# Attention divided behind the values with sums from TensorE, two-tile residual and centring steps, and more held weights at the end

### What does this kernel compute?

```python
def layer_one_tail(x, y):                      # first block, in words of this text
    return x + gate * rms_norm(y, post_norm_gain)

# second block
x = layer_norm(alpha * x + even_or_odd_mixer(x), ln_g[l, 0], ln_b[l, 0])
x = layer_norm(alpha * x + conv_ffn(x), ln_g[l, 1], ln_b[l, 1])

# dilated_mixture: three branches with log-sum-exp weights, which equals one softmax over their joined keys
wts = jax.nn.softmax(jnp.stack(lses), axis=0)
return jnp.einsum('pbsh,pbshd->bshd', wts.astype(outs[0].dtype), jnp.stack(outs))

# mla_attention: 8 heads, causal, 512 keys
p = jax.nn.softmax(s, axis=-1).astype(v.dtype)
return jnp.einsum('bhqk,bkhd->bqhd', p, v)
```

### What does the change do?

The eight joined units and the sixteen plain ones become `deferred`. Their exponentials are transposed undivided; for each block of keys a second matmul with ones over the same columns puts the sum beside the values in the bank; VectorE takes the reciprocal and writes the divided result (ScalarE's eviction and its accumulated sum go). The plain units use two banks in turn. The gate of the first block is applied by ScalarE as the scale of the eviction, so that the residual steps are plain products and sums of two tiles. Centring reads the mean from its bank, two tiles at a time. The last projection holds four tiles of weights, with places of their own for the last three.

```diff
 # TensorE, values of a unit
-                    if u["n"]:
-                        pe.wait_ge(at_mixed, u["n"])
+                    if u["left_before"]:
+                        pe.wait_ge(*u["left_before"])
...
-                            ins = mm(out, v, probs, start=(i < 2), stop=(i >= last))
+                            ins = mm(out, v, probs, start=(i < 2), stop=(i >= last and not u["deferred"]),
+                                     skip_group_check=u["deferred"])
+                            if u["deferred"]:
+                                total = PS[64 * b:64 * b + 64, u["values_bank"], B:2 * B]
+                                ins = mm(total, ONES_128[0:v.shape[0], 0:64], probs, start=False, stop=(i >= last), skip_group_check=True)
 # ScalarE
+                    if u["deferred"]:
+                        fn(x, x, ACT.Exp, bias=UNIT_MAX[u["n"] % 3][:, at:at + 1], scale=-1.0).then_inc(at_exp, 1)
+                        return
                     fn(x, x, ACT.Exp, bias=UNIT_MAX[u["n"] % 3][:, at:at + 1], scale=-1.0,
                         accum_out=UNIT_DEN[u["n"] % 3][:, at:at + 1]).then_inc(at_exp, 1)
...
                 def mixed(u):
+                    if u["deferred"]:
+                        return
...
                 for i in range(n + 5):
-                    if 0 <= i - 5 < n:
-                        mixed(units[i - 5])
-                    if even and i == 13:
-                        squares()
...
+                        if x == 0 and 0 <= i - 5 < n:
+                            mixed(units[i - 5])
 # VectorE
+                def divided(u):
+                    dve.wait_ge(at_values, u["done"])
+                    if u["divided"] > 1:
+                        dve.wait_ge(at_divided, u["divided"] - 1)
+                    bank = PS[:, u["values_bank"], :]
+                    nc.vector.reciprocal(TOTALS, bank[:, B:2 * B]).then_inc(me.signals(dve_step), 1)
+                    dve.wait_ge(*me.last)
+                    stt(u["dst"], bank[:, 0:B], 1 / 128, TOTALS, ALU.mult, ALU.mult).then_inc(me.signals(at_divided), 1)
...
-                    if i >= 2:
+                    if 0 <= i - 2 < n and not units[i - 2]["deferred"]:
                         normalise(units[i - 2])
+                    if 0 <= i - 5 < n and units[i - 5]["deferred"]:
+                        divided(units[i - 5])
 # residual of the first block
+PRENORM, EVEN_IN = ((0, 2), (2, 2), (4, 2), (6, 1), (7, 1)), ((0, 1), (1, 1), (2, 2), (4, 2), (6, 2))
-                return [feat(w, 128 * n, src, z(n), nk=nk, n=n) for n in range(KD)]
+                return [feat(w, 128 * n, src, z(n), nk=nk, n=n, scale=GB[:, n:n + 1]) for n in range(KD)]
+            def added(k, n):
+                tiles, root = slice(k, k + n), RS.unsqueeze(1).broadcast_to([P, n, T])
+                dve.wait_ge(*me.last)
+                tt(Z[:, tiles, :], Z[:, tiles, :], root, ALU.mult).then_inc(me.signals(dve_step), 1)
+                dve.wait_ge(*me.last)
+                tt(X[:, tiles, :], X[:, tiles, :], Z[:, tiles, :], ALU.add).then_inc(me.signals(normed, n), n)
-                    for k in range(KD):
-                        dve.wait_ge(*me.last)
-                        stt(z(k), z(k), GB[:, k:k + 1], RS, ALU.mult, ALU.mult).then_inc(me.signals(dve_step), 1)
-                        dve.wait_ge(*me.last)
-                        tt(X[:, k, :], X[:, k, :], z(k), ALU.add).then_inc(me.signals(normed), 1)
+                    for k, n in PRENORM:
+                        added(k, n)
 # layer norm
             def centred(k):
                 dve.wait_ge(*me.last)
-                tt(X[:, k, :], X[:, k, :], MEAN, ALU.subtract).then_inc(me.signals(dve_step), 1)
+                tt(X[:, k:k + 2, :], X[:, k:k + 2, :], MEAN_PS.unsqueeze(1).broadcast_to([P, 2, T]), ALU.subtract) \
+                    .then_inc(me.signals(dve_step), 1)
             def normalised(n):
+                for k in range(0, KD, 2):
+                    for i in (k, k + 1):
                         dve.wait_ge(*me.last)
+                        stt(X[:, i, :], X[:, i, :], LNG[:, n, i:i + 1], RS, ALU.mult, ALU.mult) \
                             .then_inc(me.signals(normed), 1)
+                    low(k, X[:, k, :], LNB[:, n, k:k + 1])
+                    if k == 0:
                         weights(at_split[0] + 3)
+                    if k + 2 < KD:
+                        centred(k + 2)
+                    low(k + 1, X[:, k + 1, :], LNB[:, n, k + 1:k + 2])
...
-                        nc.vector.tensor_copy(MEAN, MEAN_PS).then_inc(me.signals(dve_step), 1)
-                        for k in range(N_CENTRED):
-                            centred(k)
+                        centred(0)
                         rstd_known()
 # last projection
-        HELD = 3
+        HELD = 4
-                            pair, turn = (2, turn) if third else (3, turn) if s == "last" and last else (turn, 1 - turn)
+                            if s == "last" and i >= NF - 3:
+                                pair = 3 + i - (NF - 3)
+                                freed[pair] = (w_used, held)
+                            else:
+                                pair, turn = (2, turn) if third else (turn, 1 - turn)
```

More of the change, by code:

```diff
@@ L117, in __init__, with signals @@
         self.first = self.depth = self.base = 0
-    def signals(self, sem):
-        self.given[id(sem)] = self.given.get(id(sem), 0) + 1
+    def signals(self, sem, n=1):
+        self.given[id(sem)] = self.given.get(id(sem), 0) + n
         self.last = (sem, self.given[id(sem)])
@@ L178, in build @@
             halves.append(nc.alloc_sbuf_tensor_at(f"WTHIRD{at}", [P, 8, P], F32R, offset=ends["BIAS"] + at))
-            halves.append(nc.alloc_sbuf_tensor_at(f"WLAST{at}", [P, 8, P], F32R, offset=ends["E"] + 6 * TILE + at))
+            for i, place in enumerate((ends["E"] + 6 * TILE, ends["X"], ends["X"] + 4 * TILE)):
+                halves.append(nc.alloc_sbuf_tensor_at(f"WLAST{i}{at}", [P, 8, P], F32R, offset=place + at))
         MROPE = sb("MROPE", [2, T])
@@ L250, in build @@
         GATES = SMALL[:, 860:956]
+        TOTALS = SMALL[:, 704:832]
         SQ4, RSUB = Z[:, 8:12, :], Z[:, 30, :]
@@ L254, in build @@
         SQS, XSUM, SQSUM, MEAN2 = STAT[:, 0:2, :], STAT[:, 2, :], STAT[:, 3, :], STAT[:, 4, :]
-        MEAN = STAT[:, 3, :]
         SQM2 = STAT[:, 2:5:2, :]
@@ L331, in build @@
         acc_ready, acc_free_act, acc_free_dve = sem("acc_ready"), sem("acc_free_act"), sem("acc_free_dve")
-        at_scores, at_scaled, at_exp, at_probs, at_turned, at_turn_free, at_values, at_mixed = (
-            sem(f"at_{n}") for n in ("scores", "scaled", "exp", "probs", "turned", "turn_free", "values", "mixed"))
+        at_scores, at_scaled, at_exp, at_probs, at_turned, at_turn_free, at_values, at_mixed, at_divided = (
+            sem(f"at_{n}") for n in ("scores", "scaled", "exp", "probs", "turned", "turn_free", "values", "mixed", "divided"))
         sq_ready, sq_used, rstd_ready, normed = sem("sq_ready"), sem("sq_used"), sem("rstd_ready"), sem("normed")
@@ L353, in build @@
         gla_summed, gla_kept = sem("gla_summed"), sem("gla_kept")
+        gate_known = sem("gate_known")
         conv_ready, gelu_ready, cmp_ready = sem("conv_ready"), sem("gelu_ready"), sem("cmp_ready")
@@ L596, in unit @@
             return dict(groups=groups, turns=turns, values=values, dst=dst, scale=scale, joint=joint, diff=diff, gates=gates,
-                        late=late, width=c, side=side, n_main=n_main, softmaxes=softmaxes)
+                        deferred=not diff and gates is None, late=late, width=c, side=side, n_main=n_main, softmaxes=softmaxes)
         def group(q, k, n, bias, side=False):
@@ L705, in count_units @@
             n_unit = n_score = n_scaled = n_exp = n_prob = n_value = 0
-            mains, sides, filled = [], [], {}
+            n_divided = n_mixed = 0
+            mains, sides, filled, left = [], [], {}, {4: None, 7: None}
             for u in UNITS["even_mix"] + UNITS["odd_mix"]:
@@ L719, in count_units @@
                 n_exp += len(u["softmaxes"])
-                n_prob += len(u["softmaxes"]) if not u["diff"] else 4
+                n_prob += 4 if u["diff"] else 0 if u["deferred"] else len(u["softmaxes"])
                 n_value += 2
@@ L728, in count_units, with tile_divided @@
                 TURN_BANK.extend(5 + (u["turn"] + i) % 2 for i in range(len(u["turns"])))
+                latent = u["n"] >= len(UNITS["even_mix"]) + 16
+                m = u["n"] - (len(UNITS["even_mix"]) if u["n"] >= len(UNITS["even_mix"]) else 0)
+                u["tiles"] = (2 * (m // 4), 2 * (m // 4) + 1) if u["diff"] else (4 + m // 4 - 2,) if u["joint"] else (m // 4,)
+                u["values_bank"] = 4 if latent and u["n"] % 2 else 7
+                u["left_before"] = left[u["values_bank"]]
+                u["divided"], u["mixed"] = n_divided, n_mixed = n_divided + u["deferred"], n_mixed + (not u["deferred"])
```

(92 more changed lines are left out.)

### Where does the old version spend its time?

The page is one execution under the profiler, slowest core; times in us unless marked ns, Lnnn a source line. Parts: engine busy times, 40 slices in busy tenths (PEclk is TensorE's granted clock), DMA queues, the critical chain, the costliest instruction groups (busy, mean ns, idle before and its releaser), DMA issues.

```text
span 2055.5 us, 25200 instructions
## 1 busy us (share of the span) xinstructions
PE 1959.6 (95%) x9875; PEld 1468.0 (71%) x9875; DVE 1063.8 (52%) x2024; ACT 907.3 (44%) x1709; POOL 12.7 (1%) x28
## 2 busy tenths in 40 slices
PE   8999989999889999889999999999999899999997
PEld 3776446777457888566888888777666668888886
DVE  5623854633865222857655543442386576555324
ACT  3733763643763233664432222344487544322211
POOL 1000000000000000000000000000000000000000
PEclk8999999999989999999999999999999999999999
DMA  8431432222203432003233333425400123333222
GB/s 287 126 94 52 165 103 82 72 77 79 82 22 92 154 101 84 1 25 94 82 100 96 101 89 99 112 54 127 149 1 1 42 72 103 92 103 93 92 99 86
DMA packets 271010, 184.17 MB, mean 90 GB/s; under 512 B 17758, under 2 KB 256476, under 8 KB 269692
## 3 DMA queue, kind: packets, MB, share of 16 engines
q1 hardware_dynamic: 265181, 167.10, 27.7%
q10 hardware_dynamic: 4704, 13.31, 1.8%
q0 software_dynamic: 1008, 2.15, 0.3%
HBM read 180.27 MB, written 2.27 MB: 89 GB/s over the span
## 4 chain that ended last, share of the span: by engine, by line
PE 84%; DVE 7%; ACT 5%; issue 1%; DMA 1%; DVEq 0%; ACTq 0%; SPq 0%
PE PS L944 19%; PE PS L946 19%; PE PS L945 19%; PE PS L1162 3%; PE PS L1190 3%; PE PS L1175 2%; PE PS L1110 2%; PE PS L1112 2%; PE PS L1111 2%; PE PS L1009 2%; PE PS L1008 2%; PE PS L1007 2%; DVE WLO L2228 1%; PE PS L1317 1%; PE PS L1350 1%
## 5 line engine op out<-in xcount | busy, mean ns | idle before, releaser
L945 PE MATMUL PS<-LO,WHI 128*128 128x512 f32 x1554 | 607.2, 391 | 0.0
L944 PE MATMUL PS<-HI,WHI 128*128 128x512 f32 x1442 | 572.1, 397 | 25.2 <-DVE WLO L2228 9.5
L2228 DVE TENSOR_TENSOR WLO<-RING,WHI 128x1024 fp32r<-128x1024 f32 (+3 forms) x265 | 312.6, 1180 | 542.8 <-ACT WHI L1625 542.5
L946 PE MATMUL PS<-HI,WLO 128*128 128x512 f32 x1442 | 563.6, 391 | 0.0
L1625 ACT ACTIVATE WHI<-RING 128x1024 fp32r<-128x1024 f32 (+3 forms) x265 | 270.5, 1022 | 480.0 <-PE PS L946 319.2
L944 PEld LDWEIGHTS PS<-HI,WHI 128*128 128x128 f32 x1442 | 272.0, 189 | 102.3 <-issue 25.8
L945 PEld LDWEIGHTS PS<-LO,WHI 128*128 128x128 f32 x1554 | 293.7, 189 | 60.5 <-issue 1.7
L946 PEld LDWEIGHTS PS<-HI,WLO 128*128 128x128 f32 x1442 | 271.6, 188 | 57.6
L1742 ACT ACTIVATE S<-PS 128x512 f32<-128x512 f32 x44 | 26.3, 597 | 178.9 <-PE PS L946 178.9
L1162 PE MATMUL PS<-Z 64*128 64x256 f32 (+7 forms) x416 | 84.2, 478 | 5.2 <-DVE TINY L2303 2.8
L2258 DVE TENSOR_SCALAR E<-S,VEC 128x512 f32<-128x512 f32 x44 | 24.1, 547 | 122.9 <-ACT S L1742 122.6
(11 more groups left out here) (380 smaller groups left out, 2727.2 us busy)
## 6 DMA issues: line engine op xcount, KB each, us to landing
RING<-in_ffn_w_up SPq DMA_DIRECT2D x88, 512.0 KB, 3.9
RING<-in_w_in SPq DMA_DIRECT2D x40, 512.0 KB, 3.9
RING<-in_ffn_w_down SPq DMA_DIRECT2D x38, 512.0 KB, 3.5
RING<-in_w_mod SPq DMA_DIRECT2D x32, 512.0 KB, 4.3
RING<-in_ev_w_in SPq DMA_DIRECT2D x26, 512.0 KB, 3.9
RING<-in_w_out SPq DMA_DIRECT2D x16, 512.0 KB, 4.4
RING<-in_od_w_in SPq DMA_DIRECT2D x15, 512.0 KB, 4.0
MODW<-in_w_mod ACTq DMA_DIRECT2D x4, 1024.0 KB, 20.9
```

The lines of the kernel that those rows point to most:

```text
L944: mm(bank, WHI[i2][:, i, :], hi, start=(k == 0), stop=False)
L945: mm(bank, WHI[i2][:, i, :], lo, start=False, stop=False)
L946: return mm(bank, WLO[i2][:, i, :], hi, start=False, stop=last)
L2228: tt(WLO[i2][:, 0:nk, :], raw, WHI[i2][:, 0:nk, :], ALU.subtract).then_inc(me.signals(w_split), 1)
```

### How long did it take before?

| | |
|---|---|
| median of three runs | 2058.51 us (2055.48 to 2059.82) |
| the profiled execution | 2057.34 us, span 2055.5 us |
| PE busy | 1959.6 us, 95% of the span |
| DVE busy | 1063.8 us, 52% |
| ACT busy | 907.3 us, 44% |
| chain that ended last | PE 84%, DVE 7%, ACT 5%, issue 1%, DMA 1% |

### What was expected?

TensorE was taken to bound the kernel nearly everywhere, so other engines' savings count only where it waits. Terms 6 - 2 - 0.7 - 5 - 5.5 = -7.2 us took 2058.5 to about 2051 us, range 2044 to 2058 us.

### Faster or slower?

New time over old: 1.0116, so slower.

The changed kernel takes 2082.49 us in the median (2079.22 to 2087.99), beside 2059.16 us before: 1.0116 times as long, with a 95% interval of 1.0091 to 1.014. It is 23 us slower. The profiled execution has a span of 2078.6 us.

What follows compares the result with a forecast made beforehand.

Steps and rivals of the forecast that it cites:

- The attentions: Joined and plain units: added sum matmuls, partly offset by shorter waits, cost 6 us more, with 2 to 11 possible.
- The parts away from them: Residual steps, layer norms and last projection: gains of 2, 0.7, 5 and 5.5 us where TensorE waits.
- The step that failed first: Attentions: one value matmul takes 0.064 us, so 108 and 80 added matmuls cost up to 6.9 and 5.1 us.
- The losing case that the prediction named: Attentions: weight loads double the sums' price, adding 18 us or more; about 2066 us in all; chance of slower 0.07.
- The step that failed second: Attentions: removed ScalarE and VectorE work shortens waits, returning most of 6.5 us idle in joined units, little in plain.
- The last projection: At the last projection: splits come early in their own places, ending TensorE's 3.5 us wait and slow clock; 5.5 us saved.
- The first residual step: First residual step: two-tile operations at about 1.15 us replace single-tile ones, saving about 2 us over eight tiles.
- The second residual step: Next residual step: two-tile operations save some 0.7 us.
- The layer norms: Three layer norms: copy and four centrings become one step of about 1.2 us, saving 1.6 us each, 5 us in all.

### Why was the prediction wrong?

The prediction was 2051 us, faster by 7 us; the kernel is 23 us slower. The attentions were put at a loss of 6 us and cost 29 us: 23 us of the error. The parts away from them were put at a gain of 13.2 us and gave 6 us: the other 7 us.

**The main cause: 188 added matmuls at 0.11 us each, on an engine that had little idle time.** TensorE's busy time in the two attentions grew by 11.3 + 9.6 = 20.9 us, and 20.9 / 188 = 0.111 us (a little of it is work at the lower clock after a wait). With 140 of these sums left out the kernel took 2070.14 us in place of 2082.49 us; 15 us had been expected of that, and the trace puts the difference in waits for the joined units' bank, in the lower clock behind the last of them, and in a stretch ahead of the changed code. With the 80 sums of the plain units issued twice it took 2094.64 us. With the units all divided ahead of the transposes again it took 2053.24 us, beside 2059.33 us for the kernel before.

**The step that failed first: "sixteen value matmuls take 1.02 us, so one is 0.064 us".** The sixteen are records, and a float32 matmul leaves two. A unit of the longest kind has eight blocks for its two heads and not sixteen, which the code tells: 1.02 / 8 = 0.128 us for a value matmul, and 0.117 us was measured for a sum. The count of 188 was right, so the term was 12 us where 21 us was due. The profile had the hint: over two periods of the plain units it counts 80 records of value matmuls where the code issues 40. The losing case that the prediction named, sums at twice the price of 0.064 us and about 2066 us, had the price nearly right, but for a wrong reason (a weight load for each) and with no added waits. With half of the columns in 12 sums of a period each of these gave back 0.052 us of its 0.109 us, with the same number of weight loads: the price is in the columns.

**The step that failed second: that shorter waits "give back most of the 6.5 us of idle time in the joined units".** They gave nothing back. TensorE's idle time there grew to 12.2 us, and in the plain units from 5.2 to 7.1 us. The division moved from ahead of the transposes, where TensorE had the scores of later units to do, to behind the values, where the next unit waits for the bank. At the end of the joined units it stood on VectorE behind a scaling, five low parts and a split, and TensorE waited 6.7 us (from 923.2 to 929.86 us) and ran at half speed after it. With the low parts moved behind the divisions the plain attention lost 4.2 us less. At the end of the joined units the wait fell by 5.0 us and the clock stayed full, but the low parts then came late: the next projection waited 3.9 us longer for them and lost another 1.1 us, so that 0.9 us of gain were left. The whole took 2079.46 us. So of the 29 us about 21 us are the sums and about 8 us are idle time. In the plain units the order of VectorE's queue was all of the loss beside the sums. In the joined units the shares of the bank, the queue and the lower clock were not separated: no run gave them a second bank, the obvious next trial.

**The last projection: right in cause and size.** 5.5 us were forecast and 5.5 us came, with the attentions changed and without. TensorE waits 0.5 us for the splits and no longer 3.6 us, and only the last block's rows follow its end.

**The first residual step: right.** 2 us were forecast, and 1.5 us came: a pair of tiles takes 2.6 us where two single ones took 3.0 us.

**The second residual step: wrong in sign.** 0.7 us of gain was forecast, and it lost 2.6 us in the changed kernel's trace and 1.5 to 3.9 us over the seven traces that have it. Here the next projection takes tiles as they come. VectorE is done with all tiles sooner (670.3 us in place of 672.5 us), but it writes the low parts of the third and fourth tile behind two pairs of products and sums: in the changed kernel the third tile's low part starts at 664.0 us and in the kernel before at 662.6 us, and TensorE waits 3.5 us for low parts in place of 2.4 us. The loss was 1.5 us in the two traces whose granted clock stayed at 1.00 here, and 2.6 us or more in those in which it fell. Larger operations make the total shorter and the first results later.

**The layer norms: right in cause, too large.** 1.6 us each, 5 us in all, were forecast, and 0.9 to 1.1 us each came with the attentions as before, 2.9 us in all. The reciprocal root ends last now, as forecast, but the second tile's low part stands behind a centring of 1.22 us.

**The sum by what was measured:** -6 us for the other parts, the medians with the attentions as before, and +29 us for the attentions give 23 us. The pieces of the -6 us, -1.5, +1.5, -2.9 and -5.5 us in one trace, come to -8.4 us; part of the 2.3 us between them is the second residual step, which lost 2.8 us on average over the seven traces, and the rest stays open.

### What carries over to other kernels?

Before a price per instruction is read off a row, count in the code how many instructions the row should hold: a float32 matmul here is two records. Work that moves from a half-idle engine to a full one has to be paid in full, and it frees time only where the full engine waits; ask what that wait is for, since a step that moves behind the last matmul of a unit becomes a part of the bank's hand-over and stands in line with whatever its engine's queue has ahead of it. Pairing operations helps where all results are needed at once, and harms where the next stage takes them one by one.

### What did the runs show of the hardware?

A full reciprocal on VectorE is dear. The instructions on the tile of the sums in the changed kernel, from 928 to 940 us (durations in ns, shortest, median and longest):

```profile
L2392 DVE RECIPROCAL SMALL<-PS x3: 952/957/958, 928.4 to 938.0; 128x128 f32<-128x128 f32 x3
L2394 DVE SCALAR_TENSOR_TENSOR H<-PS,SMALL x3: 291/292/292, 929.4 to 938.9; 128x128 f32<-128x128 f32 x3
```

The reciprocal of 128 columns takes 0.957 us and the product of the same size 0.292 us. The Trainium skill, "VectorE: DVE Perf Modes", section "First, the fixed hardware budget", says that the reciprocal is an iterative division with a repeat count of 8. The trace agrees in kind: it costs over three times the product, not eight times; both durations hold whatever part does not grow with the columns, and no run here separates it. The two-column reciprocal of the kernel before took 0.16 us.

A float32 matmul of 128 columns with 64 outputs costs 0.11 us on average when the matmuls of two heads, in different output halves, run side by side. One without a partner takes 0.22 us, as does, in the changed kernel, a transpose that fills all 128 outputs (two take 0.59 us and four 1.02 us in the chain of the plain units). The Trainium skill, "FP8 and Floating Point Precision", section "TensorE Precision Notes", says that true float32 takes 4 passes through the array. An estimate from it is 4 x 128 columns at 2.4 GHz, 0.213 us; two halves side by side would give 0.107 us. The trace agrees with both: 0.22 us alone, 0.109 to 0.117 us side by side.

After a wait of 6.7 us TensorE ran at its lower level, 1.2 GHz (a granted clock of 0.50 to 0.58), for the 2.85 us of work of one unit in one execution and for 4.6 us more in another with the same instructions. Where the wait at this place was 1.7 us, the granted clock stayed at 1.00. Ahead of the same attention, with the same code, one stretch took 18.4 to 21.5 us in eight executions, at a granted clock of 1.00 to 0.76.
